# Score products that alternate between partition halves, and an expert turn in four parts

**Trace summary.** How to read it: one execution, slowest core, us unless ns; L and a number is a source line. 1 busy time by engine, 2 the same in 40 slices (tenths; PEclk the granted TensorE clock), 3 DMA queues, 4 the chain that set the end, 5 groups by cost and what they waited for, 6 DMA issues and landing times. The chain is left out here.

```text
span 4782.6 us, 74374 instructions
## 1 busy us (share of the span) xinstructions
PE 4339.1 (91%) x24028; PEld 3840.1 (80%) x24029; DVE 2710.0 (57%) x5057; ACT 1845.2 (39%) x3278; POOL 1426.8 (30%) x1082
## 2 busy tenths in 40 slices
PE   8987999999969849999999999999999999999942
PEld 6876788888857749889898898999898878998920
DVE  7775522332259765566555465566656444565668
ACT  3223222322223214545444354555545333445422
POOL 0001221333425323333332243334333232343312
PEclk9998955655569869999999999999999999999965
DMA  3102100101134324556555354565646434455555
GB/s 111 53 37 82 35 31 27 36 32 36 43 135 160 117 92 158 188 174 203 173 179 185 117 192 156 191 224 185 198 147 232 135 127 142 149 188 190 180 221 224
DMA packets 419002, 655.52 MB, mean 137 GB/s; under 512 B 16465, under 2 KB 283474, under 8 KB 416562
## 3 DMA queue, kind: packets, MB, share of 16 engines
q1 hardware_dynamic: 377778, 528.61, 33.5%
q0 software_dynamic: 24704, 85.21, 4.6%
q10 hardware_dynamic: 16128, 38.15, 2.1%
HBM read 562.91 MB, written 89.00 MB: 136 GB/s over the span
## 5 line engine op out<-in xcount | busy, mean ns | idle before, releaser
L1588 PE MATMUL ex_ps_ring<-ex_xT,ex_wg 128*128 128x256 f32 (+3 forms) x12288 | 1715.2, 301 | 8.6 <-issue 8.6
L1588 PEld LDWEIGHTS ex_ps_ring<-ex_xT,ex_wg 128*128 128x128 f32 x12288 | 1681.4, 188 | 43.2 <-issue 9.1
L1601 PE MATMUL ex_ps_y<-ex_wd,ex_actT 128*128 128x512 f32 x3888 | 935.1, 400 | 6.7 <-issue 4.8
L1601 PEld LDWEIGHTS ex_ps_y<-ex_wd,ex_actT 128*128 128x128 f32 x3888 | 736.3, 191 | 185.4 <-issue 9.6
L1731 DVE TENSOR_TENSOR ex_wg<-ex_raw,ex_wg 128x1024 fp32r<-128x1024 f32 x516 | 691.5, 1341 | 184.0 <-ACT ex_wg L1647 169.1
L1647 ACT CAST ex_wg<-ex_raw 128x1024 fp32r<-128x1024 f32 x384 | 402.3, 1048 | 254.8 <-PE ex_ps_ring L1588 253.8
L1530 POOL DMA_INDIRECT expert_rows<-ex_y,ex_dest x162 | 159.2, 983 | 1076.3 <-ACT ex_y L1686 1029.9
L1538 POOL TENSOR_TENSOR ex_gate<-ex_gate,ex_sig 128x256 f32<-128x256 f32 (+2 forms) x256 | 352.4, 1379 | 410.4 <-ACT ex_sig L1674 409.8
L1543 POOL TENSOR_TENSOR ex_up<-ex_gate,ex_up 128x256 f32<-128x256 f32 (+2 forms) x256 | 341.0, 1332 | 347.6 <-DVE ex_up L1763 347.6
L1737 DVE TENSOR_TENSOR ex_wd<-ex_raw,ex_wd 128x1024 fp32r<-128x1024 f32 x256 | 334.7, 1308 | 163.6 <-ACT ex_wd L1662 162.0
L759 ACT ACTIVATE at_p<-at_ps_s,at_o 128x256 f32<-128x256 f32 (+1 forms) x384 | 159.0, 426 | 539.1 <-DVE at_o L802 500.8
(11 more groups left out here) (259 smaller groups left out, 5204.6 us busy)
## 6 DMA issues: line engine op xcount, KB each, us to landing
ex_raw<-in_w_gate_up SPq DMA_DIRECT2D x258, 1024.0 KB, 5.3
ex_raw<-in_w_down SPq DMA_DIRECT2D x128, 1024.0 KB, 4.9
co_y<-expert_rows SPq DMA_DIRECT2D x16, 2048.0 KB, 8.3
branches<-at_o ACTq DMA_DIRECT2D x48, 264.0 KB, 2.1
mi_rows<-branches SPq DMA_DIRECT2D x16, 792.0 KB, 6.7
at_v<-values SPq DMA_DIRECT2D x48, 256.0 KB, 2.6
ga_x<-in_x SPq DMA_DIRECT2D x16, 512.0 KB, 3.2
ro_x<-in_x SPq DMA_DIRECT2D x16, 512.0 KB, 3.2
```

Source lines behind the costliest of these rows:

```text
L1588: ins = pe.matmul(ring[i][:, 0:width], wG[i][:, a, k, :], xT[:, b, k, 0:width], start=(m == 0), stop=(m == 3 * KD - 1))
L1601: ins = pe.matmul(psY[j][:], actT[:, a, FU * fp + f, j * P:(j + 1) * P], wD[fp][:, b, f, :], start=(fp == 0 and m == 0), stop=(fp == DUNIT ...
```

**Timings so far.**

- time before: 4738.14 us median of 3 runs (4732.44 to 4741.26)
- the profiled execution: 4784.59 us, its span 4782.6 us, mean granted clock 0.87
- TensorE busy: 4339.1 us (91%)
- VectorE, ScalarE, GpSimd busy: 2710.0, 1845.2, 1426.8 us
- DMA: 655.52 MB, mean 137 GB/s
- attention, about 606 to 1350 us: TensorE busy 299.78 of the 300 us from 850 to 1150, at a granted clock of 0.55; 199.76 of the 200 us from 1150 to 1350, at 0.50
- mask products in attention: 108 of 512 columns (54 units with the block before), 84 of 256 columns (42 units without)
- expert stage, about 1745 to 4545 us: TensorE busy 2134.34 of the 2260 us from 2400 to 4660, at 0.97
- gate and up products by width: 6528 of 256 columns (17 slots), 3840 of 320 (10), 1152 of 384 (3), 768 of 512 (2)

**Computes.**

```python
# attention, for each of the dilations 1, 4, 16: blocks of 128 queries against
# the block before and their own block of keys
sc = jnp.einsum('bhrnqd,bhrnkd->bhrnqk', qb, kw) * scale      # d = 64
sc = jnp.where(mask, sc, NEG_INF)
m = jnp.max(sc, axis=-1, keepdims=True)
p = jnp.exp(sc - m)
l = jnp.sum(p, axis=-1, keepdims=True)
o = jnp.einsum('bhrnqk,bhrnkd->bhrnqd', p, vw) / l

# experts: rows sorted by expert
xs = xf[tok]
hgu = lax.ragged_dot(xs, w_gate_up, group_sizes) + b_gate_up[e_sorted]
gate = jnp.minimum(hgu[:, :D_FF], SWIGLU_LIMIT)
up = jnp.clip(hgu[:, D_FF:], -SWIGLU_LIMIT, SWIGLU_LIMIT)
act = (up + 1) * (gate * jax.nn.sigmoid(gate * SWIGLU_ALPHA))
y = lax.ragged_dot(act, w_down, group_sizes) + b_down[e_sorted]
```

**Patch.** In the scores, both mask products come first, and then the score products of the two halves alternate one by one. In the expert stage the turn of the next slot is divided into four parts of a quarter of the banks each; one part stands behind each of the first four down units. ScalarE and VectorE follow the same order: they take a part between the split of a gate-up piece and the split of a down piece. For that their code after the gate and up units leaves the body chosen by width, and each part, and the copy of the first down half, gets branches of its own.

```diff
@@ attention_stage, TensorE, scores
                 for half in range(2):
-                    part = slice(DH * half, DH * half + DH)
-
                     pe.matmul(psS[u][:, half, :, cols], identb[:],
                               mask[:, cols].unsqueeze(1).to_broadcast([P, 2, (2 - blk.c0) * P]), start=True, stop=False)
-                    for pr in range(2):
-                        for a, b in SPLIT3:
-                            last = pr == 1 and (a, b) == SPLIT3[-1]
-                            query = qb[blk.j % 2][part, a, 2 * u + pr, :]
-                            if blk.has_prev and blk.j > 0:
-                                ins = pe.matmul(psS[u][:, half, pr, :], query,
-                                                kb[part, b, 2 * u + pr, blk.j - 1:blk.j + 1, :], start=False, stop=last)
-                                continue
-                            for c in range(blk.c0, 2):
-                                ins = pe.matmul(psS[u][:, half, pr, c * P:(c + 1) * P], query,
-                                                kb[part, b, 2 * u + pr, (blk.j - 1 + c) % 4, :],
-                                                start=False, stop=(last and c == 1))
+                together = blk.has_prev and blk.j > 0
+                for pr in range(2):
+                    for a, b in SPLIT3:
+                        last = pr == 1 and (a, b) == SPLIT3[-1]
+                        for c in range(1 if together else blk.c0, 2):
+                            for half in range(2):
+                                part = slice(DH * half, DH * half + DH)
+                                query = qb[blk.j % 2][part, a, 2 * u + pr, :]
+                                if together:
+                                    ins = pe.matmul(psS[u][:, half, pr, :], query,
+                                                    kb[part, b, 2 * u + pr, blk.j - 1:blk.j + 1, :],
+                                                    start=False, stop=last)
+                                else:
+                                    ins = pe.matmul(psS[u][:, half, pr, c * P:(c + 1) * P], query,
+                                                    kb[part, b, 2 * u + pr, (blk.j - 1 + c) % 4, :],
+                                                    start=False, stop=(last and c == 1))
                 ins.then_inc(scores_ready, 1)
@@ experts_stage
+        def banks_of(width, part):
+
+            count = KD // per_bank(width)
+            return range(count) if part is None else range(count * part // DUNITS, count * (part + 1) // DUNITS)
+
@@ TensorE
-            def turn(s, width, first):
-
-                pe.wait_ge(x_in, 16 * ST * s + 16 * ST)
+            def turn(s, width, first, part=None):
+
+                if not part:
+                    pe.wait_ge(x_in, 16 * ST * s + 16 * ST)
                 n = per_bank(width)
-                for b in range(KD // n):
+                for b in banks_of(width, part):
                     wait(pe, bank_free, first + b + 1 - BANKS)
...
                     tiles = table_entry(pe, keep, s, TILE_CLASS, len(TILE_WIDTHS))
+                    after = table_entry(pe, keep, s + 1, TILE_CLASS, len(TILE_WIDTHS))
                     for d in range(DUNITS):
                         down(s, d, tiles)
-                    after = table_entry(pe, keep, s + 1, TILE_CLASS, len(TILE_WIDTHS))
-                    by_class(pe, after, TILE_WIDTHS, lambda width: turn(s + 1, width, use_of(s, GATED)))
+                        by_class(pe, after, TILE_WIDTHS, lambda width: turn(s + 1, width, use_of(s, GATED), d))
                     for d in range(DUNITS, 2 * DUNITS):
                         down(s, d, tiles)
@@ ScalarE
-                for d in range(DUNITS):
-                    split_next(s, d)
-                    if d == DUNITS - 1:
-                        copy_out(s, 0, width)
-                    split_down(s, DUNITS + d)
...
-            over_slots(act, keep, (0, TILE_CLASS, TILE_WIDTHS, before_turn),
-                       (1, TILE_CLASS, TILE_WIDTHS, lambda s, width: x_high(s + 1, width)),
-                       (0, TILE_CLASS, TILE_WIDTHS, lambda s, width: copy_out(s, 1, width)))
+            used = table_entry(act, keep, 0, USED, NSLOTS)
+            with act.Fori(0, NSLOTS) as s:
+                with act.If(s < used):
+                    now, after = (table_entry(act, keep, s + d, TILE_CLASS, len(TILE_WIDTHS)) for d in range(2))
+                    by_class(act, now, TILE_WIDTHS, lambda width: before_turn(s, width))
+                    for d in range(DUNITS):
+                        split_next(s, d)
+                        if d == DUNITS - 1:
+                            by_class(act, now, TILE_WIDTHS, lambda width: copy_out(s, 0, width))
+                        by_class(act, after, TILE_WIDTHS, lambda width: x_high(s + 1, width, d))
+                        split_down(s, DUNITS + d)
+                    by_class(act, now, TILE_WIDTHS, lambda width: copy_out(s, 1, width))
@@ VectorE
-                for d in range(DUNITS):
-                    split_gate_up(d, base(s) + GATED + 2 * d + 1)
-                    split_down(DUNITS + d, base(s) + GATED + 2 * d + 2)
...
-            over_slots(dve, keep, (0, TILE_CLASS, TILE_WIDTHS, before_turn),
-                       (1, TILE_CLASS, TILE_WIDTHS, lambda s, width: x_low(s + 1, width)))
+            used = table_entry(dve, keep, 0, USED, NSLOTS)
+            with dve.Fori(0, NSLOTS) as s:
+                with dve.If(s < used):
+                    now, after = (table_entry(dve, keep, s + d, TILE_CLASS, len(TILE_WIDTHS)) for d in range(2))
+                    by_class(dve, now, TILE_WIDTHS, lambda width: before_turn(s, width))
+                    for d in range(DUNITS):
+                        split_gate_up(d, base(s) + GATED + 2 * d + 1)
+                        by_class(dve, after, TILE_WIDTHS, lambda width: x_low(s + 1, width, d))
+                        split_down(DUNITS + d, base(s) + GATED + 2 * d + 2)
```

More of the change, by code:

```diff
@@ L1662, in split_down, with x_high @@
                 nc.scalar.copy(wD[d % BUFFERS][:, 0], down_unit(d)).then_inc(w_hi, 1)
-            def x_high(s, width):
+            def x_high(s, width, part=None):
                 n = per_bank(width)
-                for b in range(KD // n):
+                for b in banks_of(width, part):
                     act.wait_ge(bank_full, USES * s + n * b + n)
@@ L1738, in split_down, with x_low @@
                                 ).then_inc(w_lo, 1)
-            def x_low(s, width):
+            def x_low(s, width, part=None):
                 n = per_bank(width)
-                for b in range(KD // n):
+                for b in banks_of(width, part):
                     dve.wait_ge(x_hi, KD * s + n * b + n)
```

**After the run.** Faster: a run takes 7.2% less time than it did.

The changed kernel takes 4405.4 us (4398.78 to 4408.18) against 4739.7 us: the ratio is 0.9279, with a 95% interval of 0.9231 to 0.9326.

What follows compares the result with a forecast made beforehand. TensorE's own stream was taken to bound attention, and its waits for turned banks to cost the expert stage 76.0 us. Sum: 4738 - 125 (attention) - 40 (expert stage) = 4573 us, stated as 4575 us, range 4500 to 4670.

Steps and rivals of the forecast that it cites:

- the clock was taken as fixed: Attention: TensorE has next to no idle time at a granted clock of 0.5 to 0.56; shortening its stream shortens the stage.
- The pairs themselves: Attention scores: opposite halves run together, 54 long units at 1.4 us and 42 short at about 1.2 us, 125 us less.
- All other work behind TensorE: Attention: the 125 us gain was forecast with all work other than TensorE's hidden behind TensorE.
- 90 us gained: Expert stage: nearly all 76.0 us of waits for turned banks go, with about 15 us of slow clock: 90 us less.
- the return: Expert stage: copy-out waits of 2 to 3 us in 17 two-tile slots, 45 us back, plus 5 us for added branches.
- The rival that would have ended slower: Halves do not overlap (attention about 30 us), branch fetch gaps cost 150 us in all: about 4770 us; chance of slower 0.05.

**Why the prediction was right in direction and missed half of the gain.**

The forecast was 4575 us (4500 to 4670); measured were 4405.4 us, 334 us less than before instead of 165.

**Main cause.** In attention, score products of the two partition halves now run at the same time, and TensorE's granted clock, which was 0.54 in the units with 256-column products, is 0.96. Attention fell from 745 to 432 us between the two traces (of 4784.6 and 4408.2 us). With the alternation alone the kernel took 4469.5 us (ratio 0.946), about 260 us less. That the pairs hold the clock up is shown by three further kernels: with all products kept and only the second mask product moved from between the halves, so that these could overlap in part, the clock was 0.90, attention 482 us and the kernel 4519.6 us; with every score product issued twice in pairs, attention took 423 us, the same as with them issued once, at a clock of 0.98 to 1.00; and with half of the products, attention took 418 us at a clock of 0.88 when both mask products stood first, so that the halves could overlap, and 541 us at 0.69 when one stood between them. The idle time that TensorE now has in attention isn't needed for the higher clock: with the doubled pairs it is busy 296.9 of 306.7 us in the long part, at 0.98. How much of the higher clock a shorter score stream would give without pairs is not shown.

**The step that failed: the clock was taken as fixed.** The forecast read that TensorE had next to no idle time in attention at a clock of 0.5 to 0.56, and priced everything at that clock: 1.4 us for each long unit and 1.2 us for a short one, 125 us in all. The first half of the sentence was right and the conclusion was not. An engine that is busy 534.47 of 534.70 us and is still granted half its clock shows that busy time alone doesn't hold the clock; the question to ask was what the same work would do to the clock once it filled both halves. Nor did the forecast ask why one stretch of the stage was already at the higher clock: the page before has a 6 between the fives there, and from 840 to 880 us the clock was 0.93, with long units of 5.1 us in place of 9.3 us. A chance of a risen clock, with its time, was missing from the sum and from the range.

**The pairs themselves were sized a little low.** In the short units both kernels run at the low clock, so the effect can be read by itself. First before, then after, from one turn of the probabilities to the next:

```profile
1252.18 1.11 PE L718 MATMUL at_ps_t<-ident,at_p 128*128 128x128 f32 x4
1253.09 1.80 PE L733 MATMUL at_ps_o<-at_v,at_pT 128*128 128x64 f32 x8
1254.68 0.42 PE L695 MATMUL at_ps_s<-at_mask,at_identb 128*128 128x256 bf16 x1
1255.03 1.54 PE L706 MATMUL at_ps_s<-at_k,at_q 64*128 64x128 f32 x6
...
1258.30 1.11 PE L718 MATMUL at_ps_t<-ident,at_p 128*128 128x128 f32 x4
```

```profile
932.28 1.11 PE L720 MATMUL at_ps_t<-ident,at_p 128*128 128x128 f32 x4
...
935.35 1.54 PE L708 MATMUL at_ps_s<-at_k,at_q 64*128 64x128 f32 x12
936.83 1.11 PE L720 MATMUL at_ps_t<-ident,at_p 128*128 128x128 f32 x4
```

A unit takes 6.12 us before and 4.55 us after: 1.57 us less, 1.2 had been forecast. Twelve products now take the 1.54 us that six took. A long unit at the low clock, after:

```profile
798.80 1.06 PE L693 MATMUL at_ps_s<-at_mask,at_identb 128*128 128x512 bf16 x2
799.79 1.65 PE L704 MATMUL at_ps_s<-at_k,at_q 64*128 64x256 f32 x12
801.37 0.68 PE L720 MATMUL at_ps_t<-ident,at_p 128*128 128x128 f32 x4
```

Masks and scores take 2.57 us (798.80 to 801.37), where one half alone had taken 2.12 us (906.46 to 908.58 in the trace of before): about 1.7 us less for a unit, 1.4 had been forecast. So the pairs, priced at the low clock, are worth about 155 us (54 times 1.67 and 42 times 1.57), not 125. Attention gave about 260 us by the runs with the new scores alone, which leaves about 105 us for the clock (about 155 us between the two traces, where attention fell by 312 us). These are estimates from the rows. Of the 169 us that the forecast missed, the clock is then about 105, the pairs 30, and the expert stage 25 to 35.

The Trainium skill, "TensorEngine Tiling (Array Packing)", section "Key Properties", says that different tiles of the array can load weights and multiply in parallel; the trace agrees: with the new scores alone the starts of a pair in the unit read are 2 to 5 ns apart. The Trainium skill, "TensorE: Matmul & The Clock Gate", section "The mechanism", holds that matmuls always start in program order. With both masks first and six products of one half ahead of six of the other in the program, the trace shows two overlapping streams, the second 7 ns behind the third product of the first, so that the seventh product of the program started before the fourth; here the measurement decides.

**"All other work behind TensorE" held only just.** The forecast had everything else in attention hidden. At the high clock the turn of the probabilities waits for ScalarE's copy, 29.5 us in 33 stretches, where before it was 0.2 us. This takes a small part of the gain back.

**The expert stage: right in mechanism, about 25 to 35 us too small.** Forecast were 90 us gained and 50 us given back. The stage fell by 65 us with the whole change and by 74 us with the turn alone (kernel 4662.7 us, ratio 0.982). Idle time of TensorE in it went from 91.3 to 44.3 us, busy time from 2727.6 to 2709.8 us as the clock rose from 0.98 to 1.00: about 47 and 18 us. The waits for turned banks fell from 76.0 to 2.4 us. So the 90 us gained were right, and what was mis-sized is the return, about 27 us for 50: a wait of 2 to 3 us for the copy-out in each two-tile slot, 45 us, was forecast, and it is 13.1 us in 30 stretches, 0.8 us at most. ScalarE keeps pace: in the two-tile slots read it reaches the copy-out 0.4 us before the fourth down unit is done, no gap that the branches could explain stands between its parts, and its table loads in the stage fell from 127 to 79. The rest of the return is mostly the first down unit of a slot, which starts late by 15.9 us in all instead of 4.8, and one wait of 4.3 us for the activations, which the run with the turn alone does not have. The price is small and spread: from one slot's first gate and up product to the next slot's, a two-tile slot before another one takes 71.25 us instead of 69.80 us, and a two-tile slot before a 512-wide one 72.57 us instead of 83.81 us.

**The rival that would have ended slower** needed halves that do not overlap and a gap of about 2.5 us on ScalarE or VectorE at each small branch. Neither came.

**What to carry to other kernels.**

When TensorE is fully busy and its granted clock is low, do not price a change at that clock alone. Look whether its products fill only some of the rows; products of opposite halves issued next to each other can gain twice, by running together and by the clock. Keep products over all the rows out from between them: with the mask product moved away and nothing else changed, this kernel took 4519.6 us. Then alternate one by one: that took 4469.5 us, since six products of one half ahead of six of the other overlap only in part.

A turn that fills more banks than there are belongs in portions between units that need other banks; in all, this cost about 1.5 us for a slot that had no wait (71.25 us for 69.80), of which 0.8 us stands before the first down unit and 0.4 us behind the copy-out of the first down half.

**What the hardware showed unexpectedly.**

- TensorE starts a product of the other half beside earlier queued ones: with six of one half ahead of six of the other, the second stream began right behind the third product (7 ns in the unit read), in all 90 such units; with twelve and twelve behind the ninth; with three and three they ran in pairs from the first. In each case three products of the first half were still to come.
- Doubled score products cost nothing in attention as a whole: 423.0 us against 423.1 us, because the clock then also held in the short units (1.00 instead of 0.60 in the kernel with the alternation alone), where a unit with 24 products took about 3.2 us, against 4.55 us for one with 12 at the low clock.
- With scores in the old order the clock in the part with long units was 0.54 in one execution and 0.63 in another, and attention took 745 and 666 us. The times of the kernel before spread by over 2% (4694 to 4818 us, at mean clocks of 0.890 to 0.863).
